# One projection chunk moved from the first spectrum product into the stage between the orders

**Profiler page.** One profiled execution on the slowest core, in us unless ns is written; L12 is line 12 of the kernel. 1 busy time (PEld: TensorE's weight loads), 2 busy tenths in 40 slices (PEclk: granted clock), 3 DMA queues, 4 the chain that ended last, 5 costly groups with the idle time before them and its releaser, 6 DMA issues. The chain is left out here.

```text
span 1173.8 us, 14214 instructions
## 1 busy us (share of the span) xinstructions
PE 1088.2 (93%) x4928; PEld 840.9 (72%) x4928; DVE 850.9 (72%) x1081; ACT 584.4 (50%) x769; POOL 12.5 (1%) x32
## 2 busy tenths in 40 slices
PE   3799789999999999998999999898999779999996
PEld 1278668888888877766888877666788557888885
DVE  6699985555455545649999746554999957989887
ACT  4068864434545444537777635444888753222210
POOL 0001000000000000000000000000000000000000
PEclk8789999999999999999999999999999879999998
DMA  9999855677675435688999568778899999476531
GB/s 341 346 311 288 281 180 167 204 246 236 235 251 171 173 108 196 213 263 225 299 282 285 172 210 263 263 232 252 248 286 297 276 313 324 130 218 185 180 108 54
DMA packets 155132, 273.24 MB, mean 233 GB/s; under 512 B 11503, under 2 KB 49519, under 8 KB 153396
## 3 DMA queue, kind: packets, MB, share of 16 engines
q1 hardware_dynamic: 151605, 266.74, 71.4%
q0 software_dynamic: 3168, 5.51, 2.1%
q10 hardware_dynamic: 288, 0.08, 0.0%
HBM read 178.95 MB, written 98.57 MB: 236 GB/s over the span
## 5 line engine op out<-in xcount | busy, mean ns | idle before, releaser
L177 PE MATMUL u_pp<-uh_uhi,prj_whi 128*128 128x512 f32 x768 | 309.7, 403 | 14.2 <-DVE u_ulo L741 8.7
L179 PE MATMUL u_pp<-uh_uhi,prj_wlo 128*128 128x512 f32 x768 | 305.1, 397 | 0.0
L178 PE MATMUL u_pp<-u_ulo,prj_whi 128*128 128x512 f32 x768 | 304.7, 397 | 0.0
L177 PEld LDWEIGHTS u_pp<-uh_uhi,prj_whi 128*128 128x128 f32 x768 | 145.8, 190 | 57.0 <-issue 14.8
L179 PEld LDWEIGHTS u_pp<-uh_uhi,prj_wlo 128*128 128x128 f32 x768 | 145.7, 190 | 34.4
L178 PEld LDWEIGHTS u_pp<-u_ulo,prj_whi 128*128 128x128 f32 x768 | 146.1, 190 | 32.2
L1282 DVE TENSOR_TENSOR p_alo<-xin_pair,p_ahi 128x1024 fp32r<-128x1024 f32 x32 | 39.2, 1226 | 97.3 <-ACT p_ahi L1219 97.3
L1219 ACT ACTIVATE p_ahi<-xin_pair 128x1024 fp32r<-128x1024 f32 x32 | 33.9, 1060 | 124.0 <-PE p_ps L179 117.0
L593 ACT ACTIVATE fs_khi<-fs_k 128x1024 fp32r<-128x1024 f32 x32 | 34.0, 1062 | 42.2 <-DVE fs_k L570 42.2
L554 PE MATMUL fs_s<-fs_khi,flt_tab 64*128 64x512 f32 x256 | 50.6, 417 | 2.5 <-ACT prj_row L598 2.5
L177 PE MATMUL p_first<-uh_uhi,prj_whi 128*128 128x512 f32 x128 | 51.1, 399 | 1.6 <-DVE prj_wlo L2270 1.6
(11 more groups left out here) (212 smaller groups left out, 2112.0 us busy)
## 6 DMA issues: line engine op xcount, KB each, us to landing
xin_pair<-kseq SPq DMA_DIRECT2D x32, 512.0 KB, 4.3
kfreq<-xin_pair SPq DMA_DIRECT2D x32, 512.0 KB, 5.1
xseq<-p_xo SPq DMA_DIRECT2D x32, 512.0 KB, 7.7
p_k_re<-kfreq SPq DMA_DIRECT2D x64, 256.0 KB, 5.7
p_k_im<-kfreq SPq DMA_DIRECT2D x64, 256.0 KB, 4.9
bseq<-p_out SPq DMA_DIRECT2D x32, 512.0 KB, 5.1
prj_ws<-in_t_win SPq DMA_DIRECT2D x24, 512.0 KB
kseq<-prj_row SPq DMA_DIRECT2D x22, 512.0 KB, 4.1
```

The costliest lines, as they stand in the source:

```text
L177: nc.tensor.matmul(out, w[0], m[0], start=start, stop=False, skip_group_check=True)
L178: nc.tensor.matmul(out, w[0], m[1], start=False, stop=False, skip_group_check=True)
L179: return nc.tensor.matmul(out, w[1], m[0], start=False, stop=stop, skip_group_check=True)
```

**Old kernel.**

| what | value |
|---|---|
| median of 3 runs | 1181.8 us (1180.28 to 1186.05) |
| profiled execution | 1175.66 us, span 1173.8 us |
| mean granted TensorE clock | 0.972 of full speed |
| PE (TensorE) busy | 1088.2 us, 93% |
| DVE (VectorE) busy | 850.9 us, 72% |
| ACT (ScalarE) busy | 584.4 us, 50% |
| DMA, mean | 233 GB/s |
| `sp1`: first and last start on its spectrum tile | from 513.2 us (first load) to about 680 us |
| `btw`: its last bank is emptied at | 798.5 us |

**Computes.**

```python
D_MODEL, SEQ, D_HYENA, HYENA_ORDER = 1024, 2048, 512, 2

def _bidir_long_conv(u, k_freq, bias):
    L = u.shape[1]
    u_freq = jnp.fft.rfft(u, n=2 * L, axis=1)
    y = jnp.fft.irfft(u_freq * k_freq[None], n=2 * L, axis=1)[:, :L]
    return y + u * bias.astype(jnp.float32)

def _hyena_branch(streams, conv_w, conv_b, k_freq, bias):
    s = _short_conv(streams, conv_w, conv_b).astype(jnp.float32)   # 3 taps along the sequence
    v, x1, x2 = jnp.split(s, HYENA_ORDER + 1, axis=-1)
    z = v
    for o, g in enumerate((x1, x2)):
        z = g * _bidir_long_conv(z, k_freq[:, o], bias[o])
    return z

def reference(...):
    mod = jax.nn.silu(c) @ w_ada[layer] + b_ada[layer]
    shift, scale, gate = jnp.split(mod, 3, axis=-1)
    u = h * (1.0 + scale[:, None, :]) + shift[:, None, :]
    proj = u @ w_in[layer] + b_in[layer]            # 2048 x 1024 by 1024 x 3072
    hy_streams, hy_gate, pool_in, pool_gate = jnp.split(proj, splits, axis=-1)
    k_freq = _hyena_filters_freq(...)
    y_h = _hyena_branch(hy_streams, conv_w[layer], conv_b[layer], k_freq, hyena_bias[layer])
    y_p = _pool_branch(pool_in, pool_w[layer], pool_scale[layer])
    y = jnp.concatenate([y_h * jax.nn.silu(hy_gate), y_p * jax.nn.silu(pool_gate)], axis=-1)
    out = gate[:, None, :] * (y @ w_out[layer] + b_out[layer])
    h = _layer_norm(DEEPNORM_ALPHA * h + out, ln_g[layer], ln_b[layer])
```

**Modification.** The list of quarters of `sp1` goes from 76 to 72: its fifth, ninth, thirteenth and seventeenth steps have three quarters in place of four. The list of `btw` goes from 52 to 56. Its fourth, ninth, thirteenth and sixteenth steps get a third quarter; besides this the fourteenth goes from three to two and the fifteenth from two to three. Lists of the other stages stay as they are, and so does the order of the chunks. In all, the same 384 quarters are run.

```diff
--- before.py
+++ after.py
@@ -2378,8 +2378,8 @@
             vf, sig, sp1, btw, sp2 = plan_steps(
                 (-5, 33, [0] + 37 * [4]),
                 (-1, 17, [4, 4, 3, 3, 3, 3, 3, 2, 3, 3, 2, 3, 3, 2, 3, 2, 2, 4]),
-                (-1, 18, 19 * [4]),
-                (-1, 19, [4, 4, 3, 2, 3, 3, 2, 3, 2, 3, 2, 3, 2, 3, 2, 2, 2, 2, 2, 3]),
+                (-1, 18, [4, 4, 4, 4, 3, 4, 4, 4, 3, 4, 4, 4, 3, 4, 4, 4, 3, 4, 4]),
+                (-1, 19, [4, 4, 3, 3, 3, 3, 2, 3, 3, 3, 2, 3, 3, 2, 3, 3, 2, 2, 2, 3]),
                 (-1, 20, 14 * [4]))
```

**Estimate beforehand.** The prediction took TensorE to set the pace in the first spectrum product, with about 10.4 us of TensorE idle late between the orders. Its terms, -4.5 + 2.5 = -2 us, led to 1179.5 us, range 1175 to 1184.5.

**Outcome.** The edit cost 1.2% of the run time.

The changed kernel takes 1195.89 us (median of 4 runs, 1193.47 to 1196.43) against 1181.04 us before (4 runs). The ratio is 1.0122, with a 95% interval of 1.009 to 1.0153. The forecast was 1179.5 us, with a range of 1175 to 1184.5, so it failed on the slow side.

What follows compares the result with a forecast made beforehand.

Steps and rivals of the forecast that it cites:

- The first stage loses 4.5 us: First spectrum product: the removed chunk frees 5.5 us of TensorE, of which 4.5 us was counted on, as VectorE may limit.
- The second stage grows by 2.5 us: Between the orders: the added 5.5 us of work lengthens the stage by only 2.5 us, as idle time absorbs part.
- 1.4 us for the fourth step: Between the orders: the quarter added to the fourth step falls where TensorE is full and costs its whole 1.4 us.
- 1.1 us for the other three quarters: Between the orders: the other three quarters fall in short steps, among 10.4 us of idle time, costing 1.1 us together.
- The strongest way to end slower: VectorE's in-order queue holds the first stage at its old length while the second grows by most of the chunk: 1186 us.
- The range and the chances: Whole kernel: 1175 to 1184.5 us; faster by over 0.5% 10%, within 0.5% 82%, slower by over 0.5% 8%.

**Why the prediction was wrong.**

**The main cause of the outcome was not in the prediction: a new wait for a projection bank.** In the first spectrum product each step of TensorE had four quarters, exactly one chunk of the projection. With three quarters in the fifth step the chunks came out of step with the loop: in three steps a chunk began with the second quarter, ahead of the inverse product, and needed a bank (a buffer for matmul results) that ScalarE empties only in that step, behind four copies that swap halves. TensorE stood 3.5, 3.0 and 3.0 us, and the inverse product and all that hangs on it came late. The copies that empty the inverse product followed each other at 13.0, 13.1 and 13.1 us in place of 8.6, 7.5 and 9.5 us: 13.6 us more in three steps, of 15.4 us by which that stage grew. With the change kept whole and the bank emptied one step earlier, these three steps took 7.8, 9.0 and 8.7 us, and the kernel took 1184.53 us in place of 1195.89 us, so 11.4 us of the loss of some 15 us belongs to this wait. With one quarter moved and the chunks left out of step in 11 steps, it took 1230.5 us.

**The clock made each wait dearer.** TensorE's granted clock fell behind each gap. From 573.2 to 575.0 us it was 0.54 of full speed, and matmuls started 0.43 us apart there in place of 0.23 us. The stretches behind the three gaps show it (changed kernel: us from and to, length, busy us of PE, PEld, DVE, ACT and POOL, clock, DMA share, GB/s):

```profile
573.20:575.00 1.80, 1.78 (x5) 1.41 (x6) 1.76 (x3) 0.00 (x0) 0.00 (x0) 0.54 1.05 402
575.00:577.90 2.90, 2.90 (x11) 2.27 (x10) 1.42 (x2) 0.05 (x1) 0.00 (x0) 0.70 1.06 213
...
586.30:591.00 4.70, 4.68 (x13) 3.69 (x14) 3.19 (x4) 0.03 (x1) 0.00 (x0) 0.64 0.42 116
...
599.50:604.00 4.50, 4.50 (x13) 3.57 (x14) 3.19 (x4) 0.00 (x0) 0.00 (x0) 0.63 0.47 125
```

The matmuls say the same in the first of the three places: the 12 behind the gap, among them the whole inverse product, started over 4.4 us, and the next 12 over 2.8 us.

```profile
573.22 0.67 PE L177 MATMUL u_pp<-uh_uhi,prj_whi 128*128 128x512 f32 x1 [3.47 <-ACT prj_row L797]
...
577.65 0.40 PE L177 MATMUL u_pp<-uh_uhi,prj_whi 128*128 128x512 f32 x1
...
580.43 0.39 PE L177 MATMUL p_u<-p_ahi,p_fwd 128*128 128x512 f32 x1
```

An estimate from the windows, length times the missing share of the clock, gives 0.8 + 0.9, 1.7 and 1.7 us, 5.1 us in all. With the 9.4 us of gaps this is 14.5 us, close to the 13.6 us by which the three steps grew. No run takes the clock's part away alone. The Trainium skill, "TensorE: Matmul & The Clock Gate", section "What's actually happening", says that a clock gate lets the array run at half rate when TensorE has not been busy, and at 2.4 GHz when it has. The trace agrees, since 0.43 us is close to twice 0.23 us.

**"The first stage loses 4.5 us": wrong by itself too.** The prediction read 133.46 busy us of 136 as "TensorE sets the pace", and let VectorE's 88% hold back only 1 us of the chunk's 5.5 us. The runs without the early bank wait measured this term at nothing. With the bank emptied one step earlier the stage took 167.8 us, and with one quarter taken from each of four steps in a row 169.7 us, against 165.4 us before. Both ran a whole chunk less there. Their medians, 3.3 and 3.6 us above that of the kernel before in the same series, say the same: about what the second stage was to grow by, with no gain set against it. Part of a gain may have been taken back at the stage's end, where VectorE waits 5.4 and 4.1 us for a transpose in these two kernels. In those four steps in a row, TensorE was busy 29.79 of 35.5 us in place of all of it, and they took 35.2 us against 35.3 us. The rows of the kernel before name a likely holder, though no run lightened it: in the same four steps VectorE was busy 33.61 of 35.6 us and waited for others for only 0.9 us. The 88% is an average over a window in which its work thins out at the end. Only the last step, in which no spectrum work of TensorE is left, gave something: with the chunk taken whole from it, that end got 2.6 us shorter.

**"The second stage grows by 2.5 us": not contradicted.** It grew by 3.3 us (125.0 to 128.3). The three other kernels with the same quarters there grew by 1.7, 2.5 and 1.0 us (126.7, 127.5 and 126.0 us), and the one that got a single quarter, in the fourth step, by 2.2 us (127.2 us). One profile of each can't tell these apart. They lie around the forecast term, and they do not show how it divides into 1.4 us for the fourth step and 1.1 us for the other three quarters.

**The strongest way to end slower** that was named, VectorE's in-order queue holding the first stage at its old length, fits what the two kernels without the early wait show: 1184.53 us with the bank emptied earlier and 1184.81 us with the four steps in a row, near the 1186 us put beside it. It was not the way in which this kernel became slow. The step that failed is to count a quarter as 1.4 us of TensorE's time wherever it stands, and not to follow which chunk a step's quarters belong to and which bank they need. The code of before and the change would have told it: with 4, 4, 4, 4, 3 the sum is 19, and a chunk boundary lies behind the first quarter of each of the next steps.

**The range and the chances** rested on the argument that a move of 5.5 us can't shift the time by much more than 5.5 us. It bounds the gain, but not the loss: where in-order engines wait for each other, a shift by one place costs in each step until it is made good. The Trainium skill, "PSUM — Partial Sum Buffer", section "Engine vs sequencer instructions", says that ScalarE's and VectorE's queues are strict FIFO and that matmuls start in program order. Here the trace agrees: the inverse product stood behind the waiting quarter, and ScalarE waited 4.8, 4.7 and 4.6 us for it in the three steps. The forecast itself is 0.3 us below its own sum, since 1181.8 less 2 us is 1179.8 us; this changes nothing.

What stays open: the kernel with the bank emptied earlier and the one with four three-quarter steps in a row are still 3.5 and 3.8 us above the one that takes the chunk from the last step (1181.0 us). Both have transposes and convolutions that come a step later at the stage's end, where VectorE waits those 5.4 and 4.1 us for a transpose, a wait that the kernel before and the one without the last chunk do not have there; no run tried this alone.

**What to carry to other kernels.**

When work is spread over the steps of a loop in pieces smaller than a buffer's use, count not only the pieces per step but where each use of a buffer begins, and compare that with the place in the step at which another in-order engine releases it. Take work away in whole uses, or take enough in adjacent steps that the uses fall in step again, or move the release with it. A busy share of 98% does not make an engine the only one that sets the pace: if another in the loop waits for almost nothing either, as VectorE with 0.9 of 35.6 us here, less work on the first may come back as idle time alone.

**What the runs showed that was not expected.**

A shift by one quarter, 1.4 us of TensorE's work, cost 4.5 us in each step that it hit (13.6 us in three), and 49.6 us over a stage in which 11 steps had the wait, 4.5 us each again. By the estimate above, about a third of it was not waiting but the lower granted clock behind each gap of 3.0 to 3.5 us. Shorter gaps in that stage went both ways. Behind 2.1 us before a projection matmul, in the kernel with four three-quarter steps in a row, the clock stayed at 1.00. Behind 2.48 us before a transpose near the stage's end of the changed kernel it was 0.78 and then 0.50. In the kernel with the bank emptied earlier it stayed at 1.00 behind a gap of 2.42 us and was 0.50 behind one of 2.56 us.
